# Key rows of an RWKV-7 mixer: mixed from (1 - mu) h plus ScalarE's mu-scaled shifted rows, with the token differences formed afterwards on VectorE

## The diff under test

ScalarE now writes mu times the shifted prompt rows into `xx`, four tiles at a time, as soon as the norm has been applied to them. GpSimd writes the first row of each sequence ahead of time, and the other sample rows in four small pieces behind the norm. VectorE forms the key's rows as (1 - mu) h + `xx`. The differences, which the other five inputs need, are then formed over `xx` on VectorE alone, eight tiles at a time, behind the first and the third unit of the second weight group. The load of the shift state moves to an earlier place on SyncE's queue, and ScalarE's copy into `shift_last` moves behind the key's rows.

```diff
+                if layer == 0:
+                    sp.wait_ge(conv0_stored, 16)
+                    sp.dma_start(shprev, shift_st).then_inc(shift_loaded, 16)
                 load_rest(f"out{layer}2", 2)
 
             mlp_loads(0)
             load_group(G["kl"], "kl")
-            sp.wait_ge(conv0_stored, 16)
-            sp.dma_start(shprev, shift_st).then_inc(shift_loaded, 16)
             sp.wait_ge(x_done, OUT_X["o"])
             sp.dma_start(x_spill, x).then_inc(spilled, 16)
             sp.wait_ge(shlast_ready, 1)
...
-                four_tiles(0)
-                if between is not None:
-                    between()
-                with act.Fori(0, KT // 4 - 1) as k:
-                    four_tiles(k + 1)
+                for k in range(KT // 4):
+                    if between is not None and k + 1 < KT // 4:
+                        between(k + 1)
+                    four_tiles(k)
...
-                    act.wait_ge(h0_ready, KT)
+
+                    def shifts(c):
+
+                        act.wait_ge(h0_ready, 4 * c + 4)
+                        for k in range(4 * c, 4 * c + 4):
+                            activation(xx[:, k, 1:PROMPT], h[:, k, 0:PROMPT - 1], ACT.Copy, scale=par("mu2", k)).then_inc(shifts_made, 1)
+
+                    shifts(0)
+                    split_rows("mu2", mixed, end("out02"), shifts)
                     activation(shlast[:, :, 0:1], h[:, :, PROMPT - 1:PROMPT], ACT.Copy)
                     activation(shlast[:, :, 1:9], h[:, :, PROMPT + TSAMPLE - 1:TOK:TSAMPLE], ACT.Copy).then_inc(shlast_ready, 1)
-                    split_rows("mu2", mixed, end("out02"))
...
+            def key_row(k, i):
+
+                vec.wait_ge(shifts_made, k + 1)
+                return stt(mix[i], h[:, k, :], mu2_rest[:, ds(k)], xx[:, k, :], ALU.mult, ALU.add)
...
+            ts(mu2_rest, PAR[:, PCOL["mu2"]:PCOL["mu2"] + KT], -1.0, 1.0, ALU.mult, ALU.add)
...
                     for k in range(0, KT, 4):
                         normed(k, k + 4, 0).then_inc(h0_ready, 4)
-                    vec.wait_ge(h0_ready, KT)
-                    shifted(tt, lambda out, a: stt(out, a, -2.0, a, ALU.mult, ALU.add), link, 0, XX_SPLIT)
-                    rest_rows(MIXES["k"], lambda k, i: mix_row("k", k, i), mixed, lambda: vec.wait_ge(xx_ready, 1))
+                    vec.wait_ge(starts_made, 1)
+                    vec.wait_ge(sample_shifts, KT // 4)
+                    rest_rows(MIXES["k"], key_row, mixed)
...
                     for q in range(4):
                         split(g0 + 1 + g, name, q)
+                        if name == "kl" and g == 0 and q in (0, 2):
+                            shifted(tt, lambda out, a: stt(out, a, -2.0, a, ALU.mult, ALU.add), link, 4 * q, 4 * q + 8)
                         for m, p in pairs_at(name, g, q):
                             two_rows(m, p)
...
+            pool.wait_ge(shift_loaded, 16)
+            mu2 = PAR[:, PCOL["mu2"]:PCOL["mu2"] + KT]
+            steps.done(nc.gpsimd.memset(xx[:, :, 0:1], 0.0))
+            steps.done(nc.gpsimd.tensor_tensor(xx[:, :, PROMPT:TOK:TSAMPLE], shprev,
+                                               mu2.rearrange("p (k b) -> p k b", b=1).broadcast_to([128, KT, NSEQ]), ALU.mult))
+            steps.wait()
+            pool.sem_inc(starts_made, 1)
             square_sums(2)
-            pool.wait_ge(h0_ready, KT)
-            pool.wait_ge(shift_loaded, 16)
-            shifted(nc.gpsimd.tensor_tensor, lambda out, a: nc.gpsimd.tensor_scalar(out, a, -1.0, None, ALU.mult), pool_link, XX_SPLIT, KT)
-            pool.sem_inc(xx_ready, 1)
+            for c in range(0, KT, 4):
+                pool.wait_ge(h0_ready, c + 4)
+                steps.done(nc.gpsimd.tensor_tensor(by_sample(xx[:, c:c + 4, PROMPT:TOK])[..., 1:], by_sample(h[:, c:c + 4, PROMPT:TOK])[..., 0:TSAMPLE - 1],
+                                                   mu2[:, c:c + 4].rearrange("p (k b e) -> p k b e", b=1, e=1).broadcast_to([128, 4, NSEQ, TSAMPLE - 1]),
+                                                   ALU.mult))
+                steps.wait()
+                pool.sem_inc(sample_shifts, 1)
```

More of the change, by code:

```diff
@@ L197, in build @@
     CON = sb("con", [128, NCON])
-    w0_half, a0_half, ka_half, ka_rest, kk_neg = [
-        sb(n, [128, KT]) for n in ("w0_half", "a0_half", "ka_half", "ka_rest", "kk_neg")]
+    w0_half, a0_half, ka_half, ka_rest, kk_neg, mu2_rest = [
+        sb(n, [128, KT]) for n in ("w0_half", "a0_half", "ka_half", "ka_rest", "kk_neg", "mu2_rest")]
     at_sq = list(top)
@@ L301, in build @@
         hid_ready spilled refilled chunk_clear out_tile shlast_ready""".split()]
-    ones_set, xx_ready, xm_ready, sq_last = [sem(n) for n in ("ones_set", "xx_ready", "xm_ready", "sq_last")]
+    shifts_made, sample_shifts = sem("shifts_made"), sem("sample_shifts")
+    ones_set, starts_made, xm_ready, sq_last = [sem(n) for n in ("ones_set", "starts_made", "xm_ready", "sq_last")]
     x_loaded = [sem(f"x_loaded{i}") for i in range(4)]
@@ L333, in build @@
     MIXES = {"w": "mu1", "a": "mu4", "g": "mu5", "k": "mu2", "r": "mu0", "v": "mu3"}
-    XX_SPLIT = 10
     LAST_SQUARE = {2: 1, 4: 2}
```

## The program it belongs to

```python
def rwkv_mixer(h, shift_prev, S0, v_first, p, j):
    prev = jnp.concatenate([shift_prev[:, None].astype(h.dtype), h[:, :-1]], axis=1)
    xx = prev - h
    mu = p['rwkv_mu'][j]
    xr, xw, xk, xv, xa, xg = [h + xx * mu[i] for i in range(6)]
    r = xr @ p['rwkv_wr'][j]
    k = xk @ p['rwkv_wk'][j]
    v = xv @ p['rwkv_wv'][j]
    ...
    return out, h[:, -1], S, v_first
```

## Baseline

| | |
|---|---|
| median of 3 executions | 2698.02 us (2696.95 to 2699.26) |
| profiled execution: its own time / its span | 2693.23 us / 2691.4 us |
| TensorE matmul busy | 2602.3 us, 97% of the span |
| VectorE, ScalarE, GpSimd busy | 1610.2 us, 1323.2 us, 464.4 us |
| chain that ended last | TensorE 92%, VectorE 5%, ScalarE 1% |
| ScalarE's high half of a weight unit (mean) | 1033 ns |
| VectorE's low half of a weight unit (mean) | 1197 ns |

### Its profile

How to read it: one execution, slowest core, us unless ns; L and a number is a source line. 1 busy time by engine, 2 the same in 40 slices (tenths; PEclk the granted TensorE clock), 3 DMA queues, 4 the chain that set the end, 5 groups by cost and what they waited for, 6 DMA issues and landing times.

```text
span 2691.4 us, 67731 instructions
## 1 busy us (share of the span) xinstructions
PE 2602.3 (97%) x25420; PEld 2510.5 (93%) x25420; DVE 1610.2 (60%) x2679; ACT 1323.2 (49%) x2050; POOL 464.4 (17%) x794
## 2 busy tenths in 40 slices
PE   6999999999999889999899999999999999999997
PEld 4999999999999889999688888799999999999997
DVE  7766546664566587533565656346666466655664
ACT  4666434443344455433456666535665344433443
POOL 1322002220022200000012222222221022200222
PEclk8999999999999999999999999899999999999999
DMA  5444444444444444444101010254444444444443
GB/s 179 169 156 156 164 156 157 161 157 161 159 156 153 170 150 149 157 160 164 57 31 40 27 40 27 74 179 169 157 167 169 166 161 168 164 167 163 166 157 132
DMA packets 113617, 377.57 MB, mean 140 GB/s; under 512 B 11984, under 2 KB 22864, under 8 KB 113104
## 3 DMA queue, kind: packets, MB, share of 16 engines
q1 hardware_dynamic: 113488, 375.67, 40.3%
HBM read 363.02 MB, written 12.60 MB: 140 GB/s over the span
## 4 chain that ended last, share of the span: by engine, by line
PE 92%; DVE 5%; ACT 1%; issue 1%; DMA 0%; DVEq 0%; SPq 0%; POOL 0%; ACTq 0%; POOLq 0%
PE bank L588 26%; PE bank L586 26%; PE bank L587 26%; PE bank L699 12%; PE bank L670 1%; DVE pinv L1419 0%; DMA pext<-pool_st 0%; PE bank L847 0%; PE bank L856 0%; DVE h_lo L1329 0%; PE bank L917 0%; DVE h L1287 0%; DVE wlo L1278 0%; DVE win L375 0%; DVE x L1531 0%
## 5 line engine op out<-in xcount | busy, mean ns | idle before, releaser
L1278 DVE TENSOR_TENSOR wlo<-raw,whi 128x1024 fp32r<-128x1024 f32 (+1 forms) x672 | 801.4, 1197 | 650.7 <-ACT whi L946 629.9
L946 ACT ACTIVATE whi<-raw 128x1024 fp32r<-128x1024 f32 (+1 forms) x672 | 690.1, 1033 | 804.2 <-PE bank L588 791.4
L586 PE MATMUL bank<-h_hi,whi 128*128 128x304 f32 (+1 forms) x3264 | 972.1, 298 | 29.9 <-DVE h_lo L1306 17.4
L588 PE MATMUL bank<-h_hi,wlo 128*128 128x304 f32 (+1 forms) x3264 | 976.1, 299 | 0.0
L587 PE MATMUL bank<-h_lo,whi 128*128 128x304 f32 (+1 forms) x3264 | 969.9, 297 | 0.0
L586 PEld LDWEIGHTS bank<-h_hi,whi 128*128 128x128 f32 x3264 | 617.6, 189 | 31.9 <-issue 20.7
L588 PEld LDWEIGHTS bank<-h_hi,wlo 128*128 128x128 f32 x3264 | 618.2, 189 | 0.0
L587 PEld LDWEIGHTS bank<-h_lo,whi 128*128 128x128 f32 x3264 | 617.6, 189 | 0.1
L586 PE MATMUL bank<-act_hi,whi 128*128 128x304 f32 (+1 forms) x1376 | 410.3, 298 | 0.9 <-DVE act_lo L1388 0.9
L588 PE MATMUL bank<-act_hi,wlo 128*128 128x304 f32 (+1 forms) x1376 | 409.8, 298 | 0.0
L587 PE MATMUL bank<-act_lo,whi 128*128 128x304 f32 (+1 forms) x1376 | 407.4, 296 | 0.0
(11 more groups left out here) (236 smaller groups left out, 3316.2 us busy)
## 6 DMA issues: line engine op xcount, KB each, us to landing
raw<-W_all SPq DMA_DIRECT2D x640, 512.0 KB, 3.3
raw<-W_all SPq DMA_DIRECT2D x32, 192.0 KB, 3.1
wkv_out<-sout SPq DMA_DIRECT2D x16, 288.0 KB, 2.1
pool_weights<-W_all SPq DMA_DIRECT2D x2, 2048.0 KB, 12.6
l<-L_all SPq DMA_DIRECT2D x16, 256.0 KB, 2.9
s<-wkv_st SPq DMA_DIRECT2D x16, 256.0 KB, 2.8
x<-xT SPq DMA_DIRECT2D x4, 608.0 KB, 6.0
x_spill<-x SPq DMA_DIRECT2D x1, 2432.0 KB, 7.2
```

Of the source, the lines that this page charges most:

```text
L586: mm_(acc, wh, xh, start=first, stop=False)
L588: return mm_(acc, wl, xh, start=False, stop=last)
L946: activation(WHI[q][:, 0:n], RAW[q][:, 0:n], ACT.Copy).then_inc(whi_ready, 1)
L1278: tt(WLO[q][:, 0:n], RAW[q][:, 0:n], WHI[q][:, 0:n].bitcast(f32), ALU.subtract).then_inc(wlo_ready, 1)
```

## Expected

The prediction took TensorE, busy 97% of the span, to set the time, idling where the change acts. Its terms, -6.2 + 6.5 + 2.1 = +2.4 us, led to 2700.2 us, range 2696.5 to 2704.

## Timing with the edit

Run time stayed within half a per cent, up by 0.3%.

The changed kernel takes 2703.76 us (median of 9 executions, 2699.64 to 2708.75) against 2696.95 us for the kernel before in the same comparison (median of 9, 2691.96 to 2699.28). That is 6.8 us; the ratio is 1.003, 95% interval 1.002 to 1.004: slower by 0.3%.

The account below looks back on a forecast made before the run.

Parts of the forecast that it names:

- forecast of no change: Whole kernel: time within 0.2% of before, chance 0.82; slower by over 0.2% 0.12, faster by over 0.2% 0.06.
- its sum: Whole kernel: -6.2 for earlier key rows, +6.5 to the second group's start, +2.1 for the clock, +2.4 us in all.
- Key rows start earlier: VectorE's key rows wait only for GpSimd's last small piece, estimated 0.7 us: start 941.8 instead of 947.99, 6.2 us gained.
- The gain is lost at the second weight group: Late copy holds the weight load to about 955.7; differences and w's rows follow; TensorE starts the group 0.3 us later.
- The clock behind TensorE's idle before the second group: After nearly 8 us idle TensorE's clock is 0.50; 18 matmuls at half clock cost about 2 us.
- Stage kl in all: Key rows, second group's start and clock, -6.2 + 6.5 + 2.1, make +2.4 us; later differences fit VectorE's slack.
- The other side, 2693 us: Load lands in time, second group starts right after the first: about 2693 us; faster by over 0.2% given 0.06.

## Afterwards

### Why the forecast of no change was wrong

The main cause of the slower time is an address, not the work that was moved. The change adds a 64-byte constant, (1 - mu), among the small constants, and every buffer behind it moves by 64 bytes. In the six out stages (the MLPs' second products, which read the activation rows) TensorE then starts a matmul every 140.0 ns instead of 137.8 ns (first layer; 133.3 instead of 132.2 ns in the second), at full clock and without waits: 4.9 + 2.2 us in the changed kernel's trace. The kernel before with nothing but 64 unused bytes there took 2706.36 us against 2695.84 us, ratio 1.0035 (1.0022 to 1.0049). The changed kernel with its constant at the end of the memory took 2698.11 us, ratio 1.0012 (1.0003 to 1.0021). With the MLP's buffers alone moved by 64 bytes the kernel before was slower by 0.30% (0.19 to 0.42%).

The address (7.1 us) and stage kl, where the key rows are made (3.0 us), make 10.1 us in single profiles, more than the 6.8 us between the medians. Single executions of either kernel differ by 7 to 9 us among themselves, of which the two paces of the stage in10, which the change doesn't touch, can make 4.9 us; what closes the sum was not shown.

The step of the forecast that failed is its sum: it counted stage kl alone (-6.2 us for earlier key rows, +6.5 until the second weight group starts, +2.1 for the clock) and took the rest of the span as unchanged, with 0.82 on no change. The allocation of the constant, a line that the diff above leaves out, was given no term. That the measured median, 2703.76 us, still lies just inside the upper end of the forecast range, 2696.5 to 2704, is luck: nothing in the range was meant for an address.

Point by point:

- Key rows start earlier: forecast 6.2 us, measured 5.7. Right mechanism: the wait for the differences is gone. The norm's four tiles took 5.73 us instead of 5.43, and the mixing began 0.9 us behind them, not 0.7, which was an estimate with no row behind it.
- The gain is lost at the second weight group: forecast a start 0.3 us later than before, measured 0.2 us. The chain came as forecast: copy into shift_last at 959.0, behind the key rows, then the load of the next weights, which stands behind its store in the queue, at 960.3, split at 963.5, differences, rows for w, emptied bank at 971.3. With the copy put ahead of the key rows, at the old addresses, the kernel took 2692.97 us instead of 2698.11 us, and the second group started 4.6 us earlier.
- The clock behind TensorE's idle before the second group: forecast 2.1 us from 18 matmuls at the lower level, measured 2.8 us from 24 (their starts, against one every 137.8 ns). The lower level lasted some 6.2 us, not the 4.6 us seen elsewhere in the trace of before.
- Stage kl in all: forecast +2.4 us, measured +3.0, and +2.8 at the old addresses. This part of the forecast stands, as a sum and in its mechanism.
- The other side, 2693 us, was said to need a load that lands in time. With the early copy, at the old addresses, it did, and the median was 2692.97 us. That the figures agree is luck: the forecast meant 5 us less than 2698.02 us and no idle, and the run took 2.9 us less than the kernel before in its own comparison (2695.84 us), with 2.9 us of idle and a short fall of the clock left.

So the idea of the change is worth about 3 us in its stage (2.95 in the trace with the early copy; the medians, ratio 0.9991, 0.9982 to 1.0000, barely show it), if neither the load is held nor the rows are moved; as written it loses 3 us there and pays 7 us for an address in its profile.

### What to carry to other kernels

A new buffer, however small, is a change to every address behind it, and here 64 bytes cost 0.35%: put it at the end of the memory or allow for another matmul pace, and look at matmul counts in equal windows of stages that the change doesn't touch before explaining the stage that it does. When a copy is moved on one engine, look for the transfers that stand behind it in a queue; here a 0.5 us copy, put 13 us later, held back the next weights. Before putting work between two weight splits, look whether the engine that empties the bank stands behind it; by the timelines it did here.

### What the runs showed of the hardware

- The pace of matmuls hung on the address of the rows that they read. With the activation rows at their old place, 64 and 128 bytes further, the first layer's out stages had 510, 502 and 507 matmuls in 70 us, the second layer's 494, 490 and 493 in 65 us. Which property of the address decides was not tried.
- Stage in10 has two paces, 1127 or 1100 matmuls in 150 us (1880 to 2030), 4.9 us for the stage. Both occurred in kernels with before's addresses; the three profiles with the rows moved by 64 bytes all had the slow one, though the rows and weights that TensorE reads in in10 lie ahead of the constants and moved in none of them. Whether the address favours it stays open. It is not counted in the 7.1 us above.
- TensorE's clock fell to its lower level (0.50) behind an idle of 2.9 us in one kernel, for some 3 us, and behind 7.1 us in another, for some 6.2 us; behind 1.2 us in the kernel before it stayed full.
- VectorE and GpSimd blocked each other here. In the kernel before, VectorE's operation on ten elements took 3.19 us and ended with GpSimd's long subtraction; in the changed kernel, with GpSimd idle, the same operation on eight elements took 0.17 us (at 968.43):

```profile
941.21 6.34 POOL L364 TENSOR_TENSOR xx<-h 128x1818 f32<-128x1818 f32 x1 [10.93 <-DVE h L1287]
...
944.40 3.19 DVE L1609 SCALAR_TENSOR_TENSOR xx<-h 128x10 f32<-128x10 f32 x1
```

In the changed kernel GpSimd's piece took 1.31 us under VectorE's norm and 0.34 us behind it:

```profile
944.64 1.31 POOL L1747 TENSOR_TENSOR xx<-h,par 128x96 f32<-128x96 f32 x1 [0.18 <-POOL xx L1747]
946.13 0.34 POOL L1747 TENSOR_TENSOR xx<-h,par 128x96 f32<-128x96 f32 x1 [0.18 <-POOL xx L1747]
```

The Trainium skill says so in "SBUF — State Buffer", section "Who interferes with whom": the two share one port pair, and a VectorE instruction with two inputs from SBUF and a GpSimd instruction that reads SBUF exclude each other, each holding the pair for a whole instruction. Both operations here are of these kinds. By that rule the ten elements wait for the end of GpSimd's operation, and the trace agrees: 944.40 + 3.19 is the end of 941.21 + 6.34 within 0.05 us.
